# A recurrent head's norm, cut into three pieces and moved behind the level steps of the turn after

**Profile.** One profiled execution on the slowest core, in us unless ns is written; L12 is line 12 of the kernel. 1 busy time (PEld: TensorE's weight loads), 2 busy tenths in 40 slices (PEclk: granted clock), 3 DMA queues, 4 the chain that ended last, 5 costly groups with the idle time before them and its releaser, 6 DMA issues.

```text
span 2501.7 us, 45799 instructions
## 1 busy us (share of the span) xinstructions
PE 2388.0 (95%) x19640; PEld 2260.4 (90%) x19640; DVE 1222.3 (49%) x2261; ACT 671.7 (27%) x833; POOL 50.5 (2%) x75
## 2 busy tenths in 40 slices
PE   6999999999999899999999999999888989999999
PEld 5999999898888789999999999999776669999998
DVE  4443344466666764433556443445555435543443
ACT  3222122333233232212234222213333313221213
POOL 1000000000000000000000000000000100000000
PEclk8999999999989899999999999999899979999999
DMA  7543442433332234434433543222211612323312
GB/s 265 185 158 114 145 155 88 152 120 121 101 118 92 94 130 165 146 111 152 133 95 119 171 149 111 86 76 76 80 44 65 245 53 85 95 74 101 102 60 75
DMA packets 315294, 294.42 MB, mean 118 GB/s; under 512 B 15550, under 2 KB 286101, under 8 KB 314130
## 3 DMA queue, kind: packets, MB, share of 16 engines
q1 hardware_dynamic: 308880, 260.41, 32.2%
q0 software_dynamic: 6112, 31.75, 3.3%
q10 hardware_dynamic: 162, 0.23, 0.0%
HBM read 284.83 MB, written 7.51 MB: 117 GB/s over the span
## 4 chain that ended last, share of the span: by engine, by line
PE 87%; DVE 7%; ACT 3%; issue 2%; DMA 1%; SPq 0%; DVEq 0%; ACTq 0%
PE ps L711 25%; PE ps L713 24%; PE ps L712 24%; PE ps L742 3%; PE ps L1015 2%; DVE w_lo L1894 1%; PE ps L1336 1%; PE ps L1315 1%; PE ps L1262 1%; ACT w_hi L1453 1%; PE ps L1357 1%; PE ps L1263 1%; PE ps L1283 1%; PE ps L1051 1%; PE ps L1021 1%
## 5 line engine op out<-in xcount | busy, mean ns | idle before, releaser
L711 PE MATMUL ps<-hn_hi,w_hi 128*128 128x260 f32 (+1 forms) x2608 | 764.7, 293 | 10.3 <-DVE w_lo L1894 4.7
L713 PE MATMUL ps<-hn_hi,w_lo 128*128 128x260 f32 (+1 forms) x2608 | 748.2, 287 | 0.0
L712 PE MATMUL ps<-hn_lo,w_hi 128*128 128x260 f32 (+1 forms) x2608 | 747.9, 287 | 0.0
L1894 DVE TENSOR_TENSOR w_lo<-raw,w_hi 128x2048 fp32r<-128x2048 f32 (+5 forms) x201 | 381.3, 1900 | 337.3 <-ACT w_hi L1453 335.4
L711 PEld LDWEIGHTS ps<-hn_hi,w_hi 128*128 128x128 f32 x2608 | 501.1, 192 | 28.5 <-issue 18.4
L712 PEld LDWEIGHTS ps<-hn_lo,w_hi 128*128 128x128 f32 x2608 | 502.4, 193 | 0.1
L713 PEld LDWEIGHTS ps<-hn_hi,w_lo 128*128 128x128 f32 x2608 | 500.4, 192 | 0.0
L1453 ACT ACTIVATE w_hi<-raw 128x2048 fp32r<-128x2048 f32 (+4 forms) x193 | 318.9, 1654 | 581.7 <-DMA raw<-in_w_ffn_gu 387.3
L711 PE MATMUL ps<-hnb_hi,w_hi 128*128 128x260 f32 (+1 forms) x1456 | 416.2, 286 | 2.2 <-DVE zr L2341 1.8
L713 PE MATMUL ps<-hnb_hi,w_lo 128*128 128x260 f32 (+1 forms) x1456 | 415.4, 285 | 0.0
L712 PE MATMUL ps<-hnb_lo,w_hi 128*128 128x260 f32 (+1 forms) x1456 | 413.3, 284 | 0.0
(11 more groups left out here) (368 smaller groups left out, 2780.5 us busy)
## 6 DMA issues: line engine op xcount, KB each, us to landing
raw<-in_w_ffn_gu SPq DMA_DIRECT2D x176, 512.0 KB
raw<-in_w_ada SPq DMA_DIRECT2D x144, 512.0 KB
raw<-in_w_ffn_down SPq DMA_DIRECT2D x96, 384.0 KB
raw<-in_hg_w_in SPq DMA_DIRECT2D x32, 512.0 KB
raw<-in_w_ffn_down SPq DMA_DIRECT2D x32, 256.0 KB
raw<-in_kv_w_ada SPq DMA_DIRECT2D x16, 512.0 KB
ss<-in_state_hgrn POOLq DMA_DIRECT2D x8, 512.0 KB, 9.0
out<-ss POOLq DMA_DIRECT2D x8, 512.0 KB, 3.5
```

What stands on the lines that cost most here:

```text
L711: pe.matmul(out, wh, xh[:, half], start=start, stop=False)
L712: pe.matmul(out, wh, xl[:, half], start=False, stop=False)
L713: return pe.matmul(out, wl, xh[:, half], start=False, stop=stop)
L1894: ins = dve.tensor_tensor(w_lo[r][:, c], raw[r][:, c], w_hi[:, r, c], ALU.subtract)
```

**Starting point.**

- median of three runs: 2503.35 us (2500.15 to 2507.21)
- span of the profiled execution: 2501.7 us
- TensorE busy: 2388.0 us (95%)
- VectorE busy: 1222.3 us (49%)
- ScalarE busy: 671.7 us (27%)
- mean of one matmul of L711 on hn_hi: 293 ns
- chain that ended last: PE 87%, DVE 7%, ACT 3%, issue 2%

**Reference program.**

```python
def hgrn_layer(h, mix, a, lb, w_in, g_out, w_out):
    q, f, i, g = jnp.split(h @ w_in, 4, axis=-1)
    ...
    o, S = mix(a, heads(jax.nn.silu(q)), heads(k), heads(i), heads(log_forget))
    o = rmsnorm(o, g_out.reshape(HG_HEADS, HG_DV)).reshape(Bn, T, -1).astype(h.dtype)
    return (o * jax.nn.silu(g)) @ w_out, S
```

**Modification.** "apply" becomes "scale" (reciprocal of the samples' root, product with the output), "gain" (product with the norm's gain and the gate) and "halves" (split into high and low). They stand behind levels 0, 1 and 2 of the next turn. "stat" moves from behind tile 23 to in front of tile 22. The last turn finishes three heads instead of two, and the first turn of the loop is written out, since it has no head to scale. ScalarE waits for the older head before the squares of the last turn.

```diff
-            + norm("square") + t(16, 2) + g("level", 5) + t(18, 2) + g("outer", 1) + t(20, 2) + g("level", 6) + t(22, 2)
-            + norm("stat") + g("level", 7) + t(24, 2) + g("outs", normed) + g("kt") + t(26, 2) + g("state")
-            + t(28, 2) + norm("invert") + g("out") + t(30, 2) + ada(1) + comb + g("finish", 3) + norm("apply") + g("end"))
+    return (g("vt") + t(0, 3) + g("level", 0) + scale("scale") + t(3, 3) + g("level", 1) + scale("gain") + t(6, 3)
+            + g("level", 2) + scale("halves") + g("finish", 0)
...
+            + norm("square") + t(16, 2) + g("level", 5) + t(18, 2) + g("outer", 1) + t(20, 2) + g("level", 6) + norm("stat") + t(22, 2)
+            + g("level", 7) + t(24, 2) + g("outs", normed) + g("kt") + t(26, 2) + g("state")
+            + t(28, 2) + norm("invert") + g("out") + t(30, 2) + ada(1) + comb + g("finish", 3) + g("end"))
...
-            hgrn_step(hgrn_events(0, False), 0, False)
+            hgrn_step(hgrn_events(0, False, False), 0, False)
+            hgrn_step(hgrn_events(2, True, False), 1, False)
+            hgrn_step(hgrn_events(0), 0, False)
...
-            with T.loop(pe, 3, per):
+            with T.loop(pe, 2, per):
...
-                    elif kind == "apply":
-                        n = h if j == 2 else h - 1
+                    elif kind == "scale":
                         dve.wait_ge(head_root_s, T.at("ns", 1))
                         link(dve.reciprocal(s2[:, NP:NT], s2[:, NP:NT]))
...
+                        link(dve.tensor_tensor(s1[:].unsqueeze(1), og[:, bass.ds(h - j, 1), :], s2.unsqueeze(1), ALU.mult))
+                        T.add("ns")
+                    elif kind == "gain":
+                        link(dve.scalar_tensor_tensor(s1[:].unsqueeze(1), s1[:].unsqueeze(1),
+                                                      vec[:, bass.ds(h - j + V_HG, 1)], gg[:, bass.ds(h - j, 1), :],
+                                                      ALU.mult, ALU.mult))
+                    elif kind == "halves":
                         dve.nop(nofuse=True)
...
+                        split_act(s1[:].unsqueeze(1), o_hi[:, bass.ds(h - j, 1), :], o_lo[:, bass.ds(h - j, 1), :], head_hi)
```

More of the change, by code:

```diff
@@ L126, in loop, with hgrn_events @@
         self.per = {}
-def hgrn_events(slab, normed=True):
+def hgrn_events(slab, normed=True, scaled=True):
     t = lambda a, n: [("tiles", a, n)]
@@ L135, in hgrn_events @@
     norm = lambda kind: g(kind) if normed else []
+    scale = lambda kind: g(kind, 2) if scaled else []
     comb = g("comb") if slab == ADA_S - 2 else []
-    return (g("vt") + t(0, 3) + g("level", 0) + t(3, 3) + g("level", 1) + t(6, 3) + g("level", 2) + g("finish", 0)
+    return (g("vt") + t(0, 3) + g("level", 0) + scale("scale") + t(3, 3) + g("level", 1) + scale("gain") + t(6, 3)
+            + g("level", 2) + scale("halves") + g("finish", 0)
             + t(9, 3) + g("level", 3) + t(12, 2) + g("outer", 0) + t(14, 2) + ada(0) + g("level", 4) + g("finish", 1)
-            + norm("square") + t(16, 2) + g("level", 5) + t(18, 2) + g("outer", 1) + t(20, 2) + g("level", 6) + t(22, 2)
-            + norm("stat") + g("level", 7) + t(24, 2) + g("outs", normed) + g("kt") + t(26, 2) + g("state")
-            + t(28, 2) + norm("invert") + g("out") + t(30, 2) + ada(1) + comb + g("finish", 3) + norm("apply") + g("end"))
+            + norm("square") + t(16, 2) + g("level", 5) + t(18, 2) + g("outer", 1) + t(20, 2) + g("level", 6) + norm("stat") + t(22, 2)
+            + g("level", 7) + t(24, 2) + g("outs", normed) + g("kt") + t(26, 2) + g("state")
+            + t(28, 2) + norm("invert") + g("out") + t(30, 2) + ada(1) + comb + g("finish", 3) + g("end"))
 def last_events():
@@ L147, in last_events @@
     g = lambda kind, j=0: [(kind, j, 0)]
-    return (g("vt") + t(0, 2) + g("level", 0) + t(2, 2) + g("level", 1) + t(4, 2) + g("level", 2) + t(6, 2)
+    norm = lambda j: g("scale", j) + g("gain", j) + g("halves", j)
+    return (g("vt") + t(0, 2) + g("level", 0) + g("scale", 2) + t(2, 2) + g("level", 1) + g("gain", 2) + t(4, 2) + g("level", 2)
+            + g("halves", 2) + t(6, 2)
             + g("level", 3) + t(8, 2) + g("outer", 0) + t(10, 2) + g("level", 4) + g("square", 1) + t(12, 2) + g("level", 5)
-            + t(14, 2) + g("ada", 2) + g("outer", 1) + t(16, 2) + g("level", 6) + t(18, 2) + g("stat") + g("level", 7)
-            + g("outs", True) + t(20, 2) + g("kt") + t(22, 2) + g("state") + g("invert") + g("out") + g("apply")
-            + t(24, 2) + g("end") + g("square", 2) + t(26, 2) + g("stat") + g("stats") + g("invert") + g("apply", 2) + t(28, 4)
+            + t(14, 2) + g("ada", 2) + g("outer", 1) + t(16, 2) + g("level", 6) + g("stat") + t(18, 2) + g("level", 7)
+            + g("outs", True) + t(20, 2) + g("kt") + t(22, 2) + g("state") + g("invert") + g("out") + norm(1)
+            + t(24, 2) + g("end") + g("square", 2) + t(26, 2) + g("stat") + g("stats") + g("invert") + norm(0) + t(28, 4)
             + g("ada", 3) + g("comb"))
@@ L1606, in hgrn_step @@
                         act.wait_ge(fk_done, T.at("proj", 0 if j else 1))
+                        if j == 1:
+                            act.wait_ge(head_hi, H - 2)
                         if j == 2:
@@ L1696, in _ @@
             hgrn_step(project_events(), 1, None)
-            hgrn_step(hgrn_events(0, False), 0, 0)
+            hgrn_step(hgrn_events(0, False, False), 0, 0)
+            hgrn_step(hgrn_events(2, True, False), 1, 1)
+            hgrn_step(hgrn_events(0), 0, 2)
             per = {"slot": 8, "split": 8, "ada": 1, "proj": 2, "att": 32, "att0": 16, "att1": 16, "head": 2, "ns": 2}
-            with T.loop(act, 3, per) as i:
+            with T.loop(act, 2, per) as i:
                 for q in (1, 0):
-                    hgrn_step(hgrn_events(2 * q), q, i * 2 + (2 - q))
+                    hgrn_step(hgrn_events(2 * q), q, i * 2 + (4 - q))
             hgrn_step(last_events(), 1, 7)
@@ L2194, in hgrn_step @@
                         dve.reciprocal(s2[:, 0:NP], s2[:, 0:NP])
-                    elif kind == "apply":
-                        n = h if j == 2 else h - 1
+                    elif kind == "scale":
                         dve.wait_ge(head_root_s, T.at("ns", 1))
                         link(dve.reciprocal(s2[:, NP:NT], s2[:, NP:NT]))
[L2199 to L2202, removed]
+                        link(dve.tensor_tensor(s1[:].unsqueeze(1), og[:, bass.ds(h - j, 1), :], s2.unsqueeze(1), ALU.mult))
[5 more added lines that the diff above has]
+                    elif kind == "halves":
                         dve.nop(nofuse=True)
-                        split_act(s1[:].unsqueeze(1), o_hi[:, head, :], o_lo[:, head, :], head_hi)
-                        T.add("ns")
+                        split_act(s1[:].unsqueeze(1), o_hi[:, bass.ds(h - j, 1), :], o_lo[:, bass.ds(h - j, 1), :], head_hi)
                     elif kind == "comb":
@@ L2319, in _ @@
             hgrn_step(project_events(), 1, None, 0, C_L0 + 56)
-            hgrn_step(hgrn_events(0, False), 0, 0, 1)
+            hgrn_step(hgrn_events(0, False, False), 0, 0, 1)
+            hgrn_step(hgrn_events(2, True, False), 1, 1, 2, C_L0 + 64)
+            hgrn_step(hgrn_events(0), 0, 2, 3)
             per = {"slot": 8, "split": 8, "hi": 4, "comb": 1, "proj": 2, "att": 32, "att0": 16, "att1": 16, "head": 2,
                    "head0": 1, "head1": 1, "ns": 2, "chain": 30}
-            with T.loop(dve, 3, per) as i:
+            with T.loop(dve, 2, per) as i:
                 for q in (1, 0):
-                    hgrn_step(hgrn_events(2 * q), q, i * 2 + (2 - q), i * 2 + (3 - q), i * 8 + (C_L0 + 64))
+                    hgrn_step(hgrn_events(2 * q), q, i * 2 + (4 - q), i * 2 + (5 - q), i * 8 + (C_L0 + 72))
             hgrn_step(last_events(), 1, 7, None, C_L1)
```

**After the run.** Faster: a run takes 1.4% less time than it did.

The kernel after takes 2468.7 us (median), the kernel before 2504.5 us in the same comparison: ratio 0.986, 95% interval 0.9845 to 0.9879. It is 36 us faster; the forecast was 17 us faster, 2486 us, and its range ended at 2475.

The account below looks back on a forecast made before the run. TensorE bounds the kernel, 95% of the span, its order broken by waits for VectorE's level products. Five turns 15, last turn 2, earlier sum 2, less 2 for new waits: 17 us saved, 2486 us, between 2475 and 2496.

Parts of the forecast that it names:

- The old head's norm is what level 1 waits for: Turn's start: VectorE's norm is 3.1 us of a 3.27 us wait; moving it saves about 3 us per turn, 15 in five.
- VectorE has room between the levels: Norm behind levels 0, 1 and 2: TensorE should wait only about 1.4 us, in front of level 3.
- The last turn saves 2 us: Last turn: two tiles between levels, VectorE is the limit there, so only 2 us are counted.
- The earlier sum is worth 2 us: Sample products: squares summed earlier take away most of the 2.9 us wait in front, counted as 2 us.
- Slow matmuls follow the wait and cost some 1.5 us: After the level 1 wait: matmuls last 0.42 us instead of 0.29 for some 3 us, losing roughly 1.5 us.
- The way to the other side: Levels 2 to 5: VectorE limits, waits move there with slow matmuls, gain vanishes, about 2512 us; chance of slower 0.03.

**Why the forecast had the right direction and half the size.**

The main cause: TensorE's idle time in the recurrence and its time at the half clock both went, in about equal parts. The norm's move took away the waits in front of level 1 and the half clock behind them; the earlier sum of squares took away a second half-clock stretch in mid-turn that the forecast had not priced. In the five turns from the loop's second on, TensorE's idle time fell from 17.1 to 3.5 us, and its busy time, for the same matmuls, from 221.2 to 207.0 us, as the granted clock rose from 0.94 to 1.00 of 2.4 GHz. Together that is 27.8 of the 34.2 us by which the span shrank; the last head's turn gave 6.9 and the stage up to the five turns 2.0, and what follows was 2.5 longer, no more than the scatter of the runs.

In the table "norm" is scale, gain and halves, "sum early" has "stat" in front of tile 22 and "sum late" behind tile 23, and a wait is filled by matmuls whose results nobody reads.

| kernel | us | five turns, us | TensorE idle in them | clock in them |
|---|---|---|---|---|
| before | 2504.5 | 238.3 | 17.1 | 0.94 |
| norm at the turn's end, sum early | 2494.1 | 232.9 | 14.4 | 0.94 |
| norm at the turn's end, sum late, level 1 waits filled | 2492.4 | 230.4 | 4.6 | 0.97 |
| norm in pieces, sum late | 2484.5 | 221.9 | 5.9 | 0.96 |
| the same, waits in front of the sample products filled | 2481.2 | 222.0 | 3.7 | 0.96 |
| norm in one piece behind level 0, sum early | 2478.9 | 218.1 | 7.4 | 0.98 |
| after | 2468.7 | 210.5 | 3.5 | 1.00 |

- **The old head's norm is what level 1 waits for, and moving it is worth about 3 us a turn, 15 us in five: right.** With it gone from the end of the turn, the waits on the level 0 product fell from 18.4 to 2.3 us. With the norm put back alone the kernel took 2494.1 us, 25 us more than after. With the pieces kept and the sum late the five turns shrank by 16.4 us (238.3 to 221.9), close to the 15.
- **VectorE has room between the levels: right, and there was more of it than was counted.** The forecast put a wait of 1.4 us in front of level 3; it was 0.24 to 0.61 us in four of the five turns and nothing in one. With all pieces in one lump behind level 0 the wait in front of level 2 was 0.67 to 1.57 us per turn, and the kernel took 2478.9 us: the cutting alone is worth 10 us.
- **The last turn saves 2 us: too small.** It saved 6.9 us, 3.1 of idle time and 3.8 of TensorE's busy time, as the clock there went from 0.86 to 0.94.
- **The earlier sum is worth 2 us: this is the step that failed.** It was priced as the short wait in front of the sample products (the sixteen one-column products of the single-token sequences), 2.9 us in all, and the half clock behind them was put at nothing. With the sum put back behind tile 23 alone the kernel took 2484.5 us, so it is worth 15.8 us beside the pieces. Only 2.7 us of that are the waits; TensorE was busy 13.4 us longer with the same matmuls, and each of the six turns that wait there has matmuls at 0.42 us in place of 0.28 behind the sample products. The forecast counted the half clock at the turn's start only, 1.5 us a turn or 7.5 us in five. The clock over the five turns, 0.94 of 238 us or some 14 us lost, shows that this was about half of it.
- **Slow matmuls follow the wait and cost some 1.5 us: right behind the long waits, wrong as the whole of it.** With the level 1 waits filled by unread matmuls, and the order otherwise as before with one pass of the loop written out, the kernel took 2492.4 us, 12 us less than before. The Trainium skill, "TensorE: Matmul & The Clock Gate", section "HAM oscillation — how this bites in real kernels", describes a kernel whose waits for DMA leave the matmuls behind each of them at the lower clock. The traces here show the same behind waits for VectorE, though not behind every one: five of the six waits of 2.30 to 4.97 us had a half-clock stretch right behind level 1, and with the waits filled none had; the clock of the five turns went from 0.94 to 0.97.
- **The mid-turn stretch is not made by the short wait in front of the sample products.** With the pieces kept, the sum late and four unread matmuls in place of that wait of 0.4 to 0.5 us, the kernel took 2481.2 us against 2484.5, and the clock stayed at 0.96. The Trainium skill, "TensorE: Matmul & The Clock Gate", section "A second HAM failure mode: psum-queue depth-cycling", names short idle times between groups of matmuls as a cause of a swinging clock; here filling this one didn't bring the clock back. Moving the sum did: without the last head's turn, 19 of 24 turns with the late sum show the stretch and none of 18 with the early one. In the last head's turn it came once with the early sum too. Why the late order lowers the clock stays open: the narrow products may stand too close together, or the length and place of the turn may decide; no run tells these apart.
- **The way to the other side, that the wait only moves on and takes the half clock along,** happened in small: waits on later levels came to 3.1 us after, about half of it, 1.5 us, in the last turn. In the five turns they are up to 0.61 us and no half-clock stretch follows them.

The two parts add to less than the whole when each stands alone (the loop's pass is written out in both): 10.2 us for the sum, 19.8 us for the pieces, 35.8 us together. Where one cause of half clock was taken away, the other showed in more turns: six of six in place of four of six behind the sample products, and six of six in place of five behind the level 1 waits.

**What to carry to other kernels.**

A wait of the engine that bounds the kernel is priced at its own length plus what the granted clock shows behind it, and the clock is read over whole turns, not at the one wait in view. Vector work that nothing needs soon goes into the gaps of a chain in pieces that are smaller than the gaps. Narrow products that stand in a row deserve a look at the clock of the matmuls behind them, even if nothing waits there.

**What the runs showed of the hardware.**

- Adding work can make the kernel faster: 144 unread matmuls, 106 of them in the five turns, in place of waits, made it 12 us faster, as the clock of the five turns went from 0.94 to 0.97.
- The clock also fell to the half without a wait of TensorE: behind the sum, level 7 and sixteen one-column products, in five of six turns with the wait filled, and in none of 18 turns of the kernels with the sum one pair of tiles earlier, the last head's turn left out, where one of three such kernels shows it.
- A wait of the same length did not always bring the half clock: in the kernel before, behind a level 1 wait of 2.30 us the matmuls kept 0.28 us, and behind one of 2.32 us in the next turn but one they went to 0.42 us. With the norm in one piece, waits of 1.55 and 1.57 us in front of level 2 were enough.
